# Two fused transformer blocks on one core: summing the conditioning products over partitions by moving the accumulator instead of loading it as weights

### What does this kernel compute?

```python
c_act = jax.nn.silu(c)
for layer in range(DEPTH):                      # first block
    mod = c_act @ ada_w[layer] + ada_b[layer]   # (1024) @ (1024, 6 * 1024)
    sh1, sc1, g1, sh2, sc2, g2 = jnp.split(mod[:, None, :], 6, axis=-1)
    h = x * (1.0 + sc1) + sh1
    ...

def modulation(cond, w_mod, b_mod):             # second block
    m = jax.nn.silu(cond) @ w_mod + b_mod
    return jnp.split(m, 3, axis=-1)
```

### Which lines change?

For 16 of the 20 tasks (all but 0, 1, 7 and 15) the sum over partitions is made in two steps. `ada_sum_pe` loads a 128 x 32 block of ones as weights, four times, and each time moves 256 columns of the accumulator through; the four results go to four groups of 32 output partitions of one PSUM bank, so that each group holds 32 equal rows of 256 sums. ScalarE copies this 128 x 256 result into the accumulator (`ada_row_act`). TensorE then transposes its two halves of 128 columns (`ada_turn_pe`), and VectorE reads one column of each group in place of the 8 adjacent columns. The four tasks left keep `ada_pe`.

```diff
+        WHOLE = (0, 1, 7, 15)
...
+        def ada_sum_pe(e, n):
+
+            p = fill_bank(e, ("ada_col", n), ("mods", n))
+            e.wait_ge(*on("ada_sum", n, 7))
+            for i in range(4):
+                t = mm(e, p[32 * i:32 * i + 32, 0:256], ones[:, 0:32], acc[:, n % 2, 256 * i:256 * i + 256], True, True, True)
+            t.then_inc(*P.up("ada_row", n))
+
+        def ada_row_act(e, n):
+            e.wait_ge(*on("ada_row", n))
+            afn(e, acc[:, n % 2, 0:256], bank("ada_col", n)[:, 0:256], ACT.Copy).then_inc(*C.up("ada_rowc", n))
+
+        def ada_turn_pe(e, n):
+            e.wait_ge(*on("ada_rowc", n))
+            for j in range(2):
+                t = tr(e, bank("ada_col", n)[:, 256 + j * 128:384 + j * 128], acc[:, n % 2, j * 128:j * 128 + 128])
+            t.then_inc(*P.up("ada_col", n))
+
         def ada_dve(e, n):
...
-            e.scalar_tensor_tensor(dst, bank("ada_col", n)[:, 0:8], one, modb[:, r, :], ALU.add, ALU.add).then_inc(
-                *V.up("mods", n))
+            src, add = bank("ada_col", n)[:, 0:8], modb[:, r, :]
+            if n not in WHOLE:
+                src = bank("ada_col", n)[:, 256:512].rearrange("p (j t r) -> p j t r", j=2, t=4)[:, :, :, 0]
+                dst, add = (x.rearrange("p (t j) -> p j t", j=2) for x in (dst, add))
+            e.scalar_tensor_tensor(dst, src, one, add, ALU.add, ALU.add).then_inc(*V.up("mods", n))
```

In the programs of the engines the sum and the transposes stand apart, with other work between them, and VectorE's last step is moved behind them. In the even mixer, for example, on TensorE, and for task 5 and one VectorE move:

```diff
-            ada_pe(e, 2)
+            ada_sum_pe(e, 2)
             keys()
             unit_pe(10)
+            ada_turn_pe(e, 2)
             within(0)
...
             turn(0)
             turn(1)
             chunk(3)
+            ada_turn_pe(e, 4)
             unit_pe(1)
-            ada_pe(e, 5)
             weigh(0)
             weigh(1)
+            ada_sum_pe(e, 5)
             unit_pe(3)
+            ada_turn_pe(e, 5)
...
-            some(steps, 1)
-            ada_dve(e, 3)
-            some(steps, 3)
+            some(steps, 4)
             state(1)
             some(steps, 5)
+            ada_dve(e, 3)
```

In the delta mixer's loop over six levels, in which TensorE and VectorE take turns, and behind it:

```diff
-                if lv == 3:
-                    ada_pe(e, 11)
+                if lv == 1:
+                    ada_sum_pe(e, 11)
+                if lv == 2:
+                    ada_turn_pe(e, 11)
+            ada_sum_pe(e, 12)
...
             values(0)
+            ada_turn_pe(e, 12)
...
-                if c == 1:
-                    ada_pe(e, 12)
```

More of the change, by code:

```diff
@@ L940, in even_pe @@
             unit_pe(0)
-            ada_pe(e, 3)
+            ada_sum_pe(e, 3)
             chunk(1)
             unit_pe(2)
+            ada_turn_pe(e, 3)
             scores(0)
@@ L948, in even_pe @@
             unit_pe(4)
-            ada_pe(e, 4)
+            ada_sum_pe(e, 4)
             turn(0)
@@ L964, in even_pe @@
             add_x_pe(e)
+            ada_sum_pe(e, 6)
             turn(2)
             turn(3)
+            ada_turn_pe(e, 6)
             def between(i):
@@ L971, in between @@
                     weigh(3)
-                if i == 2:
-                    ada_pe(e, 6)
             out_rows_pe(e, "e_out", e_mix, (("e_mx", 1), ("e_mx", 3), ("g_mix", 0), ("g_mix", 1)), "r0", between, E_OUT)
@@ L1012, in even_act @@
             afn(e, ge2, ge2, ACT.Exp).then_inc(*C.up("g_ex"))
+            ada_row_act(e, 2)
             proj(10, flat(e_gg[:, 0:2, :]), fn=ACT.Silu)
@@ L1017, in even_act @@
             proj(0, flat(e_qk[:, 0:2, :]), 128 ** -0.5)
+            ada_row_act(e, 3)
             chunk(1)
@@ L1023, in even_act @@
             chunk(2)
+            ada_row_act(e, 4)
             chunk(3)
@@ L1026, in even_act @@
             weighed(1)
+            ada_row_act(e, 5)
             heads_act(e, "g_n", g_oT, 4, S(8, 8, 256), S(8, 8, 256), 1.0 / 128, lambda i: ("g_oT", 3))
@@ L1029, in even_act @@
             softmax(3)
+            ada_row_act(e, 6)
             weighed(2)
@@ L1099, in even_dve @@
             proj(9, e_gv[:, :, 256:512], tokens=True)
-            ada_dve(e, 2)
             e.wait_ge(*on("g_tr"))
@@ L1103, in even_dve @@
             some(steps, 3)
+            ada_dve(e, 2)
             for m in range(2):
@@ L1117, in even_dve @@
             state(2)
-            ada_dve(e, 4)
             some(steps, 4)
@@ L1122, in even_dve @@
             turned(1)
+            ada_dve(e, 4)
             some(steps, 4)
@@ L1126, in even_dve @@
                 *V.up("e_ev", 1))
-            ada_dve(e, 5)
             some(steps, 4)
@@ L1130, in even_dve @@
             proj(3, flat(e_qk[:, 6:8, :]))
+            ada_dve(e, 5)
             gate_dve(e, "g_n", g_oT, e_gg, e_mix[:, 4:8, :], 4, cv1("evn"), "g_mix", on("e_ev", 11))
@@ L1137, in even_dve @@
             turned(3)
+            ada_dve(e, 6)
             scale_dve(e, "e_out", 2, "r0", g_rows)
@@ L1141, in even_dve @@
             some(steps, 8)
-            ada_dve(e, 6)
         def gate_dve(e, kind, oT, gate, dst, n, wcol, out_kind, gate_ready):
@@ L1843, in delta_pe @@
             unit_pe(6)
-            ada_pe(e, 8)
-            for n in range(7, 10):
-                unit_pe(n)
+            ada_sum_pe(e, 8)
+            unit_pe(7)
+            unit_pe(8)
+            ada_turn_pe(e, 8)
+            unit_pe(9)
             heads_pe(e, "d_k", 8, S(4, 8, 256))
             unit_pe(10)
+            ada_sum_pe(e, 9)
             unit_pe(11)
-            ada_pe(e, 9)
+            ada_turn_pe(e, 9)
             unit_pe(12)
             turn("d_kt", d_k, "d_ktc", lambda i: ("d_kn", i))
+            ada_sum_pe(e, 10)
             unit_pe(13)
+            ada_turn_pe(e, 10)
             turn("d_vt", d_v, "d_vtc", lambda i: ("d_cv", 8 + i))
@@ L1860, in delta_pe @@
                 decays(i)
-            ada_pe(e, 10)
             rows_pe(e, "r1", mods[:, 8, :])
@@ L1944, in delta_pe, with between @@
                     values(c + 1)
-                if c == 1:
-                    ada_pe(e, 12)
             take_yt(e, "r1")
             heads_pe(e, "d_n", 8, S(8, 8, 256), lambda i: add_x_pe(e, ((i // 2, i % 2),)))
-            out_rows_pe(e, "d_out", d_mix, [("d_mix", i) for i in range(4)], "r1",
-                        lambda i: ada_pe(e, 13 + i) if i < 2 else None)
+            def between(i):
+                if i in (1, 2):
+                    ada_turn_pe(e, 12 + i)
+                if i in (0, 1):
+                    ada_sum_pe(e, 13 + i)
+            out_rows_pe(e, "d_out", d_mix, [("d_mix", i) for i in range(4)], "r1", between)
         def delta_act(e):
@@ L1987, in delta_act @@
                     copy_in(n + 2)
+                if n in (5, 8):
+                    ada_row_act(e, 8 + n // 8)
                 dst = (d_q, d_k, d_v)[s][:, 2 * i:2 * i + 2, :]
@@ L2013, in delta_act @@
                 turned("d_kt", d_ke, "d_ktc", i)
+            ada_row_act(e, 10)
             gate(1)
@@ L2026, in delta_act @@
             afn(e, d_iv, bc(K("ident"), 16), ACT.Copy, scale=0.0).then_inc(*C.up("d_z"))
+            ada_row_act(e, 11)
+            ada_row_act(e, 12)
             for i in range(4):
@@ L2035, in delta_act @@
             heads_act(e, "d_n", d_oT, 8, S(8, 8, 256), S(8, 8, 256), 1.0 / 128, lambda i: ("d_oT", 3))
+            for n in (13, 14):
+                ada_row_act(e, n)
         def delta_dve(e):
@@ L2122, in delta_dve @@
                 t.then_inc(*V.up("d_kge", i))
+            ada_dve(e, 10)
             for i in range(2):
@@ L2140, in delta_dve @@
                 mask = K("level")[:, lv * 64:(lv + 1) * 64]
-                if lv in (0, 4):
-                    ada_dve(e, 10 + lv // 4)
+                if lv == 3:
+                    ada_dve(e, 11)
                 for i in range(2):
@@ L2168, in delta_dve @@
             some(steps, 1)
+            ada_dve(e, 12)
             for c in range(4):
@@ L2191, in delta_dve @@
                 scale_dve(e, "d_out", c, "r1", g_rows)
-                if c == 1:
-                    ada_dve(e, 12)
                 some(steps, 1 if c < 3 else 5)
@@ L2197, in delta_dve @@
             ada_dve(e, 13)
-            some(steps, 4)
+            some(steps, 8)
             ada_dve(e, 14)
-            some(steps, 4)
         def rms_dve(e, kind, src, base, gi, dst, ready, mcols=None, u=None):
@@ L2341, in attn_pe @@
             plain(("a_q", 2))
-            ada_pe(e, 16)
+            ada_sum_pe(e, 16)
             both(("a_v",), 0)
+            ada_turn_pe(e, 16)
             heads_pe(e, "a_q", 6, S(7, 8, 256))
@@ L2346, in attn_pe @@
             P.also("used", ("a_v",))
+            ada_sum_pe(e, 17)
             plain(("a_av", 1))
+            ada_turn_pe(e, 17)
             for j in range(6):
@@ L2352, in attn_pe @@
             scores(0)
-            ada_pe(e, 17)
             plain(("a_bg", 1))
@@ L2369, in between @@
             def between(i):
+                if i == 1:
+                    ada_turn_pe(e, 18)
                 for n in range(4 * i + 4, 4 * i + 8):
@@ L2373, in between @@
                 if i == 0:
-                    ada_pe(e, 18)
+                    ada_sum_pe(e, 18)
```

(16 more changed lines are left out.)

### What did one profiled run look like?

How to read it: one execution, slowest core, us unless ns; L and a number is a source line. 1 busy time by engine, 2 the same in 40 slices (tenths; PEclk the granted TensorE clock), 3 DMA queues, 4 the chain that set the end, 5 groups by cost and what they waited for, 6 DMA issues and landing times.

```text
span 1914.0 us, 25765 instructions
## 1 busy us (share of the span) xinstructions
PE 1793.4 (94%) x10458; PEld 1147.8 (60%) x10458; DVE 774.6 (40%) x1545; ACT 303.7 (16%) x649; POOL 52.3 (3%) x89
## 2 busy tenths in 40 slices
PE   4999999999999989998999999999999799999998
PEld 3886754444444438788857444444444487768875
DVE  5557422222221226766853222222211457534273
ACT  1111311010000022331122101000000222220121
POOL 0100000000000000000000000000000010010000
PEclk9988999999999989999998999999999899999999
DMA  9857589999999985764374999999999674115301
GB/s 405 340 221 282 206 357 426 425 425 425 424 425 426 426 344 201 271 219 160 147 316 194 386 424 425 425 424 425 425 424 425 243 277 176 65 67 190 124 22 44
DMA packets 82117, 576.89 MB, mean 301 GB/s; under 512 B 9148, under 2 KB 11452, under 8 KB 12800
## 3 DMA queue, kind: packets, MB, share of 16 engines
q1 hardware_dynamic: 70992, 494.65, 62.9%
q0 software_dynamic: 10992, 80.43, 11.1%
HBM read 573.98 MB, written 1.06 MB: 300 GB/s over the span
## 4 chain that ended last, share of the span: by engine, by line
PE 68%; DMA 19%; SPq 6%; DVE 5%; issue 2%; ACT 1%; DVEq 0%; ACTq 0%
PE ps L335 66%; DMA wbuf<-in_moe_gu 8%; SPq L1373 6%; DMA hma<-in_moe_gu 5%; DMA slab<-in_moe_gu 4%; DVE hma L550 2%; PE ps L339 2%; DMA wP<-in_moe_gu 1%; SPq L1388 1%; DMA slab<-in_ada 0%; ACT slab L342 0%; DVE slab L2900 0%; DVE slab L2897 0%; DMA wbuf<-in_od_out 0%; DVE hma L347 0%
## 5 line engine op out<-in xcount | busy, mean ns | idle before, releaser
L335 PE MATMUL ps<-slab 128*128 128x128 f32 (+9 forms) x3224 | 551.3, 359 | 13.2 <-DMA slab<-in_moe_gu 9.7
L335 PEld LDWEIGHTS ps<-slab 128*128 128x128 f32 (+4 forms) x3224 | 347.1, 172 | 193.0 <-issue 165.6
L335 PE MATMUL ps<-hma,wbuf 128*128 128x256 f32 (+1 forms) x1520 | 341.8, 386 | 0.9 <-DVE hma L347 0.9
L335 PE MATMUL ps<-wbuf,slab 128*32 128x512 f32 (+3 forms) x1088 | 314.6, 613 | 19.0 <-DMA wbuf<-in_moe_gu 18.9
L335 PEld LDWEIGHTS ps<-hma,wbuf 128*128 128x128 f32 (+1 forms) x1520 | 290.1, 192 | 46.7 <-issue 5.1
L342 ACT ACTIVATE slab<-ps 128x256 f32<-128x256 f32 (+4 forms) x125 | 58.7, 476 | 1031.2 <-PE ps L335 1021.5
L335 PEld LDWEIGHTS ps<-wbuf,slab 128*32 128x32 f32 (+2 forms) x1088 | 98.0, 135 | 157.5 <-issue 118.6
L335 PE MATMUL ps<-hma,slab 128*32 128x512 f32 (+2 forms) x472 | 184.0, 604 | 7.8 <-DMA hma<-in_moe_gu 7.8
L1591 DVE TENSOR_TENSOR slab<-ps,slab 128x256 f32<-128x256 f32 x44 | 18.7, 425 | 393.7 <-ACT slab L342 393.7
L335 PE MATMUL ps<-slab,cst 128*32 128x512 f32 (+5 forms) x490 | 132.0, 554 | 10.1 <-ACT slab L342 8.9
L550 DVE SCALAR_TENSOR_TENSOR hma<-wbuf,cs,hma 128x1024 f32<-128x1024 f32 x102 | 130.7, 1281 | 7.4 <-DMA wbuf<-in_ada 4.2
(11 more groups left out here) (272 smaller groups left out, 1555.4 us busy)
## 6 DMA issues: line engine op xcount, KB each, us to landing
wbuf<-in_moe_gu SPq DMA_DIRECT2D x89, 1024.0 KB, 24.7
slab<-in_moe_gu SPq DMA_DIRECT2D x71, 1024.0 KB, 20.5
wbuf<-in_ada POOLq DMA_DIRECT2D x60, 1024.0 KB, 6.0
wbuf<-in_moe_d SPq DMA_DIRECT2D x55, 1024.0 KB, 25.7
hma<-in_moe_gu SPq DMA_DIRECT2D x47, 1024.0 KB, 24.2
cst<-in_moe_gu SPq DMA_DIRECT2D x34, 1024.0 KB, 23.3
wbuf<-in_od_in SPq DMA_DIRECT2D x30, 1024.0 KB, 4.8
hma<-in_moe_d SPq DMA_DIRECT2D x25, 1024.0 KB, 25.7
```

Source lines behind the costliest of these rows:

```text
L335: return e.matmul(o, lhsT, rhs, start=start, stop=stop, skip_group_check=skip)
```

### What were the times without the change?

| What | Value |
| --- | --- |
| Time, median of 3 runs | 1911.74 us (1907.74 to 1913.14) |
| The profiled execution's own time | 1915.79 us |
| Its span in the profile | 1914.0 us |
| TensorE matmul busy | 1793.4 us, 94% |
| VectorE busy | 774.6 us, 40% |
| ScalarE busy | 303.7 us, 16% |
| Chain of waits, share by engine | TensorE 68%, DMA 19%, DMA issue queue 6%, VectorE 5% |
| All matmuls of `ada_pe` together | x320, 42.0 us busy |

### What was expected?

TensorE was taken to bound the kernel in the mixer stages; 10.6 us from 16 tasks plus task 5's 1.51 us wait gave 12 us, less a third: 8 us, 1904 us, between 1897 and 1912.

### Faster or slower?

Faster: a run takes 1.0% less time than it did.

| Kernel | Time, us | Ratio to before, 95% interval |
| --- | --- | --- |
| Before | 1909.74 median of 4 (1906.67 to 1913.14) | |
| Changed | 1890.03 median of 4 (1887.31 to 1894.76) | 0.9895 (0.9873 to 0.9918) |
| Changed, second set, beside its own runs of before (1909.94) | 1894.53 median of 5 (1887.29 to 1899.02) | 0.9924 (0.9892 to 0.9956) |
| Changed, third set, beside its own runs of before (1911.85) | 1891.83 median of 4 (1889.84 to 1898.90) | 0.9888 (0.9871 to 0.9904) |

A forecast was written before the change was run, and what follows sets the result against it.

The forecast's parts named there:

- A sum over four groups of 32 output partitions takes the time of one: In each changed task's sum on TensorE: four 256-column matmuls run side by side in two steps of 0.22 us, 0.44 us.
- changing between the whole and the divided array: At each new sum on TensorE: an allowance of 0.1 us per task for the change of array mode.
- The transposes: Behind each new sum on TensorE: two transposes add four instructions at 0.125 us, 0.50 us per task.
- The discount of a third: Off the 12 us gain, leaving 8 us: transposes waiting for ScalarE, PSUM banks held longer, delta-mixer waits for VectorE, load-fed expert stages.
- TensorE's wait of 1.51 us for the sum of conditioning task 5: At task 5, TensorE's wait for VectorE's sums should go, its sum now coming behind the weighing of two heads.
- the TensorE time of the tasks: In 16 tasks' sums: TensorE hold falls from 1.70 to about 1.04 us each, saving 10.6 us.
- the four groups running one after another: In the new sums, the slower case: 1.76 us, a task costs 2.3 us, 10 us added, 1921 us; chance of slower 0.08.

### Why the prediction had the right direction and half the size

The main cause of the gain is the time for which the sums hold TensorE. Sixteen tasks held it 27.8 us and now hold it 14.0 us, 13.8 us less, and nearly all of that reaches the end. With the new order of the programs but the old sums the kernel took 1907.96 us; with the new sums as well, in the same comparison, it took 1894.53 us, 13.4 us less, uncertain by some 7 us. The firmer figure is the other way round: 48.6 us of sums added made the kernel 44.4 us longer.

- **A sum over four groups of 32 output partitions takes the time of one.** The forecast said 0.44 us plus 0.1 us for changing between the whole and the divided array. The sum holds TensorE 0.57 us, and each repeat of it 0.43 us. This step was right, but for 0.09 to 0.10 us more that the last instruction ahead of most sums takes. The Trainium skill says in "TensorEngine Tiling (Array Packing)", Key Properties, that such tiles operate independently and that changing the tiling mode drains TensorE. The trace agrees with the first part: 0.43 us for eight instructions of 0.22 us each. The change of mode costs what the rows show on either side: 0.57 - 0.43 = 0.14 us that a first sum costs over a repeat, and the 0.09 to 0.10 us ahead of it. How much of that is the drain, no run here shows.
- **The transposes were mis-sized.** The forecast counted the two transposes of a task as four instructions and 0.50 us. The trace shows two instructions, x2, and 0.22 us in most tasks, 4.4 us in all 16 where 8.0 us were counted. The forecast had carried over the pairing that a 32-bit matmul shows. The trace of the kernel before has a group of eight transpose instructions that holds TensorE 1.00 us; the row does not say how many transposes that is, but the program does: two heads of four transposes each.
- **The discount of a third was wrong, and it is the step that cost most in the sum.** The forecast took 4 of 12 us off for waits on ScalarE, longer-held PSUM banks, VectorE in the delta mixer and the experts' loads, with no row that gave their size. With the sum issued eight times, 48.6 us of busy TensorE time were added and the kernel took 44.4 us longer, 0.91 of it. ScalarE's copies cost no wait that shows in TensorE's rows at the transposes. The longer-held banks did cost something, 1.34 and 0.61 us of waits of TensorE. The first expert stage passed the earlier start on: in the profiled executions it starts 9.0 us earlier (214.77 and 205.77), and the delta mixer behind it 8.4 us earlier (709.48 and 701.05). The stage takes 494.6 to 495.7 us in all eight traces, whenever it starts. The 9.0 us themselves are in part chance: three executions of the changed kernel reach that start at 203.54, 205.77 and 209.22 us.
- **In the delta mixer a loss was expected and a wait went.** The forecast counted on the end of TensorE's wait of 1.51 us for the sum of conditioning task 5, and gave the new place of that sum on TensorE as the reason. The wait went, but for another reason: with that sum put back to its old place the wait stayed away. VectorE no longer stands 11.05 us for task 4's result before it begins task 5; that this is the reason is read from the timelines, not tested alone. And the delta mixer gave up a wait that the forecast did not name: VectorE had stood 9.01 us for the accumulator that task 10 occupied, and TensorE then 3.11 us for VectorE. With task 10 (and task 5's sum) put back, these were 10.09 and 5.00 us, and the kernel took 1896.51 against 1891.83 us, though the intervals of the two overlap.
- **The sum, put right:** 13.8 us of TensorE time and the two waits of 1.5 and 3.1 us make 18.4 us. With the cost ahead of the sums taken off (1.2 to 1.5 us) and the net gain in waits of 4.3 us in place of the two, it is some 17 us. Measured were 19.7, 15.4 and 20.0 us. The forecast's 8 us lacks 3.2 us for the TensorE time of the tasks (10.6 us forecast, 13.8 us measured), 3.1 us for the wait in the delta mixer and 4 us for the discount.

The way in which the kernel would have become slower, the four groups running one after another, would have made a repeat of the sum cost 1.76 us; it cost 0.43 us.

What stays open: the order alone measured 2 us (ratio 0.9984, up to 1.0), though its trace lacks 4.6 us of waits. Executions of the changed kernel lie between 1887.29 and 1899.02 us, in part with the granted clock (1887.3 us at 0.975, 1892.65 us at 0.969), so a difference of 2 to 3 us isn't settled by these runs. Nor is why the clock dips in the delta mixer: in the stretch from 826 to 836 us of the changed kernel it is 0.83, and task 10's sum takes 1.01 us there in place of 0.57; the changed kernel's other two traces show the same 1.01 us, and with the new order and the old sums the clock at that sum is 1.00.

### What carries over to other kernels?

Where TensorE is busy nearly all the time, count a small operation by how long it holds TensorE from its start to the next start, and let that time reach the end unless a row shows what would take it back. A sum over partitions is cheaper with the data moving through a narrow block of ones in four output groups than with the data as weights and one column moving, even with a copy and two transposes behind it (0.57 + 0.22 us, and 0.1 us on the instruction ahead, against 1.70 us here). And when a step is split, look at who waits for the buffer: an accumulator shared by every second task makes a late sum hold up VectorE's next accumulation, and through it TensorE.

### What did the runs show of the hardware?

- Eight 32-bit matmul instructions of 256 columns in four groups of 32 output partitions hold TensorE 0.43 us when they repeat, two steps of 0.22 us. The Trainium skill, "FP8 and Floating Point Precision", TensorE Precision Notes, has true FP32 as four passes through the array; an estimate by that is 4 x 256 columns at 2.4 GHz, 0.43 us, for a matmul, and the trace agrees with it.
- A 32-bit transpose of 128 x 128 is one instruction that holds TensorE 0.11 us, half of what a whole 32-bit matmul with 128 columns takes: eight of those, 16 instructions, hold it 1.78 to 1.88 us, 0.22 to 0.24 us each.
- A matmul with one column is not cheap: 16 instructions with 128 x 128 loads hold TensorE 1.70 us, 0.106 us each. The Trainium skill, "TensorEngine Tiling (Array Packing)", Instruction Overhead, says that a matmul with one column has the same latency as one with 60; no run here compares those two. The trace shows that one column costs nearly what 128 columns cost in a transpose, 0.11 us, so the columns are not what is paid for here.
